# A decoder layer on eight cores: index sums further behind, causal bias on GpSimd, and a new order of some weights, ones and inverses

## The edit

Sums in the index stage run four steps behind the scores instead of two, with a ring of six ReLU tiles instead of four, and the row copies and statistics follow two steps later. The causal bias of the 14 diagonal blocks is added by GpSimd, with a bias tile made once, instead of by VectorE. The memory values' weights (`vm`) take weight buffer 0 and are loaded right after the memory keys' (`km`); the memory queries' weights (`qm`) take buffer 1 and come last, and the latent queries' temporaries lie in buffer 0. The ones beside the latent values are set in four pieces between the casts instead of in one piece behind them. The casts of the latent weights wait for steps 56, 84 and 112 of the first attention's 144. In the latent attention the inverses of blocks 0 and 2 of the second group of queries go to ScalarE.

```diff
+        def held_back(gen, waits):
+            for wait in waits:
+                yield 0.0
+                pool.wait_ge(wait[0], wait[1])
+                next(gen)
...
-             "ckv": (win_d, C_CKV, 288, GK_NORM, 1), "km": (wmem_d, 0, 512, GK_MEM, 1), "vm": (wmem_d, 512, 512, GK_MEM, 1),
-             "qm": (win_d, C_QM, 512, GK_NORM, 0)}
+             "ckv": (win_d, C_CKV, 288, GK_NORM, 1), "km": (wmem_d, 0, 512, GK_MEM, 1), "vm": (wmem_d, 512, 512, GK_MEM, 0),
+             "qm": (win_d, C_QM, 512, GK_NORM, 1)}
...
-            NR = 4
-            rt = [scr[:, r * 1024:(r + 1) * 1024].rearrange("p (h k) -> p h k", h=2) for r in range(NR)]
+            NR = 6
+            rt = [(scr[:, r * 1024:(r + 1) * 1024] if r < 4 else maskT[:, 14336 + (r - 4) * 1024:14336 + (r - 3) * 1024]).rearrange("p (h k) -> p h k", h=2) for r in range(NR)]
...
-            LAGI = 3
+            LAGS = 4
+            LAGI = LAGS + 1
...
+            cfar = maskT[:, 16384:16512]
+
+            def pool_diagonals():
+                yield -1.0
+                n = pl_inc(pool.tensor_scalar(out=cfar, in0=cbig[:], scalar1=1e26, scalar2=None, op0=ALU.mult))
+                pool.wait_ge(pl.s, n)
+                for i in reversed(TILES):
+                    b = last_block[i]
+                    yield min(4 * b + 3 + LAGI + 4, LI) / LI
+                    pool.wait_ge(ix_row.s, b + 1)
+                    diagonal = row(i)[:, i * 128:(i + 1) * 128]
+                    pool.tensor_tensor(out=diagonal, in0=diagonal, in1=cfar, op=ALU.add)
...
-                for n in range(0, NS + 2, 2):
+                for n in range(0, NS + LAGS, 2):
...
-                    if n >= 2:
-                        pe_sum(n - 2)
-                        pe_sum(n - 1)
+                    if n >= LAGS:
+                        pe_sum(n - LAGS)
+                        pe_sum(n - LAGS + 1)
...
-                            dve.scalar_tensor_tensor(out=row(i)[:, i * 128:(i + 1) * 128], in0=cbig[:, :], scalar=1e26, in1=row(i)[:, i * 128:(i + 1) * 128], op0=ALU.mult, op1=ALU.add)
...
-                part(load_stage(["ckv"])), meanwhile=(banks[0], 12))
+                part(({"sp": ckv_load["sp"], "pool": held_back(ckv_load["pool"], [(at_pv.s, at_pv.b + n) for n in (56, 84, 112)])}, nothing)), meanwhile=(banks[0], 12))
...
-            spare = [wb[1][:, k, :].bitcast(F32).rearrange("p (h d) -> p h d", h=8) for k in range(6)]
+            spare = [wb[0][:, k, :].bitcast(F32).rearrange("p (h d) -> p h d", h=8) for k in range(6)]
...
-                        pool.memset(vbu[:, :, :, 64:128], 1.0).then_inc(ones_set.s, 1)
-                        yield 1.0
+                        for k in range(4):
+                            yield 0.15 + 0.15 * k
+                            pool.memset(vbu[:, 4 * k:4 * k + 4, :, 64:128], 1.0).then_inc(ones_set.s, 1)
...
-                        part(ones_stage(), 2.0, 3.0), meanwhile=(pairs[0][:, 1, :], 5))
+                        part(ones_stage()), meanwhile=(pairs[0][:, 1, :], 5))
...
-                        part(load_stage(["km"], [... three gate blocks ...]), 0.0, 0.35), part(load_stage(["qm", "vm"]), 0.36, 1.0), ...
+                        part(load_stage(["km", "vm"], [... three gate blocks ...]), 0.0, 0.5), part(load_stage(["qm"]), 0.55, 1.0), ...
...
-                run(part(attention_stage(..., lambda step: step[0] >= 1 and step[:2] != (3, 3), ...
+                run(part(attention_stage(..., lambda step: step[0] >= 2 and step[:2] != (3, 3) or step[0] == 1 and step[1] % 2 == 1, ...
```

More of the change, by code:

```diff
@@ L1494, in build_program @@
             nothing = lambda: None
-            run(part(({"pool": pool_signs(), "pe": pe_index(), "act": act_rows_then_deviation(), "dve": dve_index()}, nothing)),
+            run(part(({"pool": pool_diagonals()}, nothing), None, None), part(({"pool": pool_signs(), "pe": pe_index(), "act": act_rows_then_deviation(), "dve": dve_index()}, nothing)),
                 part(load_stage(["va", "za"], [(win_d[0:1024, C_G + dc * 128:C_G + (dc + 1) * 128], 8, 128, gw[:, dc], GK_NORM, gate_w if dc == 7 else None, None) for dc in range(8)]), 0.1, 0.95), meanwhile=(banks[0], 13))
@@ L1542, in build_program @@
                            [keep[:, 3072 + 512 * k:3584 + 512 * k] for k in range(2)], [keep[:, 4096 + 512 * k:4608 + 512 * k] for k in range(2)])
+            ckv_load, _ = load_stage(["ckv"])
             run(part(attention_stage(None, pair_steps, pair_scores(lambda h: qaT[(h % 2) * 64:(h % 2) * 64 + 64, h // 2, :], lambda h: kaT[(h % 2) * 64:(h % 2) * 64 + 64, h // 2, :]),
                                      pair_values(vau), causal_span, 64 ** -0.5, mask_A, yT[0], memory=part_memory, begin_busy=4)),
-                part(load_stage(["ckv"])), meanwhile=(banks[0], 12))
+                part(({"sp": ckv_load["sp"], "pool": held_back(ckv_load["pool"], [(at_pv.s, at_pv.b + n) for n in (56, 84, 112)])}, nothing)), meanwhile=(banks[0], 12))
         es_mask.close()
@@ L2060, in build_program @@
                         part(load_stage([], [(win_d[0:1024, C_G + 1024 + dc * 128:C_G + 1024 + (dc + 1) * 128], 8, 128, fw[dc], GK_NORM, fl_w if dc == 3 else None, None) for dc in range(4)]), 1.0, 1.1),
-                        part(ones_stage(), 2.0, 3.0), meanwhile=(pairs[0][:, 1, :], 5))
+                        part(ones_stage()), meanwhile=(pairs[0][:, 1, :], 5))
                 with ExitStack() as ps_:
                     run(part(tables_stage([(CQB, SQB, 8, 16, G_QNB)]), 0.7, 0.75), part(latent_heads_stage(ps_, ckvT, wukv, 2, True, kbT, GC_KB, None, krope, krss, vbu)),
-                        part(load_stage(["km"], [(win_d[0:1024, C_G + 1024 + (4 + k) * 128:C_G + 1024 + (5 + k) * 128], 8, 128, fw2[k], GK_NORM, fl_w if k == 2 else None, None) for k in range(3)]), 0.0, 0.35), part(load_stage(["qm", "vm"]), 0.36, 1.0), part(memory_stage(ps_, qbT[:, 2, 0:1024].rearrange("p (a d) -> p a d", a=2), [k.rearrange("p i d -> p (i d)").rearrange("p (h d) -> p h d", h=4) for k in (krsq, kr_b)])),
+                        part(load_stage(["km", "vm"], [(win_d[0:1024, C_G + 1024 + (4 + k) * 128:C_G + 1024 + (5 + k) * 128], 8, 128, fw2[k], GK_NORM, fl_w if k == 2 else None, None) for k in range(3)]), 0.0, 0.5), part(load_stage(["qm"]), 0.55, 1.0), part(memory_stage(ps_, qbT[:, 2, 0:1024].rearrange("p (a d) -> p a d", a=2), [k.rearrange("p i d -> p (i d)").rearrange("p (h d) -> p h d", h=4) for k in (krsq, kr_b)])),
                         part(latent_queries_begin(cqT, wuq, (17.5 / 20, 18.5 / 20), [[(bh_free.s, bh_free.b + 14), (bh_v.s, bh_v.b + 16)], [(bh_free.s, bh_free.b + 15)]]), None, None),
@@ L2071, in build_program @@
             with ExitStack() as pt:
-                run(part(attention_stage(pt, pair_steps, pair_scores(lambda h: qbT[0:96, h, :], lambda h: kbT[0:96, h, :], True), crossed_values(vbu), causal_span, 96 ** -0.5, lambda step: None, yT[1], True, lambda step: step[0] >= 1 and step[:2] != (3, 3), z_ld[0], begin_busy=3)), part(heads_begin("qm", [pairs[0], pairs[1]], hT, 2.0, [(at_p.s, at_p.b + len(pair_steps) - 1), (at_p.s, at_p.b + len(pair_steps))]), None, None), part(fetch_stage(0, zb_d[:, :, :], yT[1][:]), -1.0, -0.9), part(fetch_stage(1, zm_d[:, :, :], yT[2][:])))
+                run(part(attention_stage(pt, pair_steps, pair_scores(lambda h: qbT[0:96, h, :], lambda h: kbT[0:96, h, :], True), crossed_values(vbu), causal_span, 96 ** -0.5, lambda step: None, yT[1], True, lambda step: step[0] >= 2 and step[:2] != (3, 3) or step[0] == 1 and step[1] % 2 == 1, z_ld[0], begin_busy=3)), part(heads_begin("qm", [pairs[0], pairs[1]], hT, 2.0, [(at_p.s, at_p.b + len(pair_steps) - 1), (at_p.s, at_p.b + len(pair_steps))]), None, None), part(fetch_stage(0, zb_d[:, :, :], yT[1][:]), -1.0, -0.9), part(fetch_stage(1, zm_d[:, :, :], yT[2][:])))
         wg = ring(es, "wg", [128, 3, 8, 128], BF16, 2)
```

## The program it belongs to

```python
h = rms_norm(x, g_norm); proj = h @ w_in          # (2048, 1024) @ (1024, 7912), then split
# branch A: an indexer picks 256 keys for each query
dots  = einsum('bqhc,bsc->bhqs', q_i, k_i) * 64 ** -0.5       # 8 index heads of 64
index = einsum('bhqs,bqh->bqs', relu(dots), w_i * 8 ** -0.5)
index = where(causal, index, -1e30);  _, idx = top_k(index, 256)
o_a   = softmax attention of q_a over the keys idx, 8 heads of 64
# branch B: latent attention, 8 heads, 64 + 32 rotary dims, values of 64
q_b = rms_norm(c_q) @ w_uq;  k_nope, v_b = split(rms_norm(c_kv) @ w_ukv)
o_b = dense causal softmax attention
# branch M: 4 heads of 128 over 256 memory tokens
k_m, v_m = split(rms_norm(mem) @ w_mem_kv);  o_m = softmax(q_m k_m) v_m
ys = (o_a * silu(z_a), o_b * silu(z_b), o_m * silu(z_m))
x = x + (sum of sigmoid(gate_n) * (ys_n @ w_branch_n)) @ w_out
```

## The kernel as it stood

| | before |
|---|---|
| time, median of 3 runs | 1230.49 us (1223.82 to 1230.75) |
| the profiled execution, own time | 1229.65 us |
| its span on the slowest core | 1228.4 us (cores 1217.4 to 1228.4) |
| TensorE busy | 1086.2 us, 88% |
| VectorE busy | 892.4 us, 73% |
| ScalarE busy | 868.2 us, 71% |
| GpSimd busy | 347.1 us, 28% |
| chain that ended last | TensorE 58%, VectorE 11%, ScalarE 10%, issue 9%, DMA 6%, GpSimd 4% |

### One profiled run, no edit

One profiled execution on the slowest core, in us unless ns is written; L12 is line 12 of the kernel. 1 busy time (PEld: TensorE's weight loads), 2 busy tenths in 40 slices (PEclk: granted clock), 3 DMA queues, 4 the chain that ended last, 5 costly groups with the idle time before them and its releaser, 6 DMA issues.

```text
span 1228.4 us, 23268 instructions; the slowest of 8 cores (1217.4 to 1228.4 us)
## 1 busy us (share of the span) xinstructions
PE 1086.2 (88%) x6664; PEld 490.5 (40%) x6664; DVE 892.4 (73%) x1323; ACT 868.2 (71%) x1377; POOL 347.1 (28%) x633
## 2 busy tenths in 40 slices
PE   2888888999998998889997978888999968999998
PEld 1542333444443442222373434443433423444444
DVE  6768888999999658777765846639765547878634
ACT  3767887999996668999864746697999585444300
POOL 3343333354445661000035445600000200222200
PEclk9999999999999998999998989999999999999999
DMA  8513321134556701000034831130000402766796
GB/s 224 170 35 73 73 69 36 37 101 126 150 149 170 134 18 39 1 1 2 2 69 110 235 115 61 53 138 1 1 1 1 137 2 62 221 196 186 211 313 236
DMA packets 158091, 121.56 MB, mean 99 GB/s; under 512 B 36496, under 2 KB 131856, under 8 KB 157712
## 3 DMA queue, kind: packets, MB, share of 16 engines
q1 hardware_dynamic: 141552, 90.18, 27.9%
q10 hardware_dynamic: 16416, 29.89, 7.2%
HBM read 87.34 MB, written 28.31 MB: 94 GB/s over the span
## 4 chain that ended last, share of the span: by engine, by line
PE 58%; DVE 11%; ACT 10%; issue 9%; DMA 6%; POOL 4%; PEldq 1%; SPq 1%; ACTq 1%; POOLq 0%; DVEq 0%; PEld 0%
PE bank L330 37%; PE bank L1107 7%; PE bank L1121 4%; ACT sb_keep L1033 3%; DMA sb_stg<-w_in 2%; DVE sb_keep L1338 2%; PE bank L1130 2%; PE bank L1299 2%; PE bank L1285 2%; DMA sb_stg<-w_mem 2%; POOL sb_wb L279 1%; PE bank L1132 1%; ACT sb_pT L1033 1%; DMA sb_stg<-w_uq 1%; DVE sb_bhss L1801 1%
## 5 line engine op out<-in xcount | busy, mean ns | idle before, releaser
L330 PE MATMUL bank<-sb_wb,sb_hT 128*128 128x512 bf16 (+3 forms) x1024 | 191.7, 342 | 6.8 <-ACT sb_hT L419 3.3
L1439 DVE TENSOR_SCALAR_CACHE_REDUCE sb_keep<-sb_irow,sb_bmid 128x384 bf16<-128x384 f32 (+2 forms) x144 | 169.8, 1247 | 2.2 <-POOL sb_bmid L1402 0.5
L1033 ACT ACTIVATE sb_pT<-bank 128x1024 bf16<-128x1024 f32 (+1 forms) x160 | 149.1, 979 | 15.0 <-PE bank L1107 7.7
L1033 ACT ACTIVATE sb_keep<-bank 128x1024 bf16<-128x1024 f32 (+1 forms) x144 | 131.4, 1003 | 5.2 <-PE bank L1107 5.0
L330 PEld LDWEIGHTS bank<-sb_wb,sb_hT 128*128 128x128 bf16 x1024 | 91.9, 99 | 92.3 <-issue 14.7
L1044 DVE TENSOR_TENSOR sb_keep<-sb_keep,sb_maskT 128x1024 bf16<-128x1024 bf16 (+3 forms) x160 | 97.2, 633 | 36.8 <-ACT sb_keep L1033 36.8
L279 POOL TENSOR_TENSOR sb_wg<-sb_stg,sb_gk 128x1024 bf16<-128x1024 f32 x9 | 17.5, 1945 | 274.3 <-DMA sb_stg<-w_in 173.5
L279 POOL TENSOR_TENSOR sb_wb<-sb_stg,sb_gk 128x1024 bf16<-128x1024 f32 (+1 forms) x42 | 78.7, 1878 | 51.4 <-DMA sb_stg<-w_in 33.8
L1321 ACT ACTIVATE sb_keep<-bank 128x1024 bf16<-128x1024 f32 (+3 forms) x86 | 76.7, 917 | 23.1 <-PE bank L1285 21.8
L1107 PE MATMUL bank<-sb_qbT,sb_kbT 96*128 96x512 bf16 (+3 forms) x320 | 84.9, 348 | 8.5 <-ACT sb_pT L1033 5.8
L330 PE MATMUL bank<-sb_yT,sb_wbn 128*128 128x512 bf16 x384 | 88.8, 379 | 0.4 <-PEq L80 0.4
(11 more groups left out here) (266 smaller groups left out, 2141.9 us busy)
## 6 DMA issues: line engine op xcount, KB each, us to landing
sb_stg<-w_in SPq DMA_DIRECT2D x57, 512.0 KB, 5.2
sb_keep<-x SPq DMA_DIRECT2D x16, 512.0 KB, 5.2
ga<-sb_maskT SPq DMA_DIRECT2D x32, 256.0 KB, 2.6
out<-sb_oo ACTq DMA_DIRECT2D x32, 256.0 KB, 5.9
sb_hg<-ga ACTq DMA_DIRECT2D x29, 256.0 KB, 4.2
sb_hr<-gb ACTq DMA_DIRECT2D x25, 256.0 KB, 4.7
sb_stg<-w_br SPq DMA_DIRECT2D x24, 256.0 KB, 4.3
sb_wb<-x SPq DMA_DIRECT2D x17, 256.0 KB, 9.0
```

What stands on the lines that cost most here:

```text
L330: inst = pe.matmul(ps_ap, lhsT=lhs_of(kc), rhs=rhs_of(kc), start=(kc == 0), stop=(kc == kch - 1))
L1033: act.activation(out=pT[n % NP][:, :, lo:hi], in_=pairs[n % 2][:, :, lo:hi], func=AF.Exp, scale=float(scale)).then_inc(at_p.s, 1)
L1439: dve.tensor_scalar(out=jv[r][:, 0:(i + 1) * 128], in0=row(i), scalar1=mid[:, c:c + 1], scalar2=0.0, op0=ALU.is_ge, op1=ALU.add, accum_out ...
```

## On the chip

The kernel now needs 1.5% less time.

| | before | after |
|---|---|---|
| time, median | 1228.69 us (4 runs, 1223.82 to 1230.75) | 1206.66 us (4 runs, 1204.79 to 1207.62) |
| ratio after / before | | 0.9845, 95% interval 0.9816 to 0.9875 |
| span of the slowest core, profiled | 1228.4 us | 1203.6 us |
| spans of all cores, profiled | 1217.4 to 1228.4 us | 1197.5 to 1203.6 us |

The kernel is 1.5% faster. In the profiled executions the spans of the cores also lie closer together, 11.0 us from the fastest to the slowest before and 6.1 us after, but that does not show an effect of the change, as in the other three executions of the changed kernel it was 7.7 to 10.9 us.

What follows compares the result with a forecast made beforehand. Four stretches had different limits: near-balanced engines in the index stage, TensorE's waits around the latent keys, VectorE's inverses, early casts. Terms 7 + 3 + 6 + 1 + 0.5 = 17.5 us, taken as 16 off 1230.5: 1214.5 us, range 1206 to 1225.

Steps and rivals of the forecast that it cites:

- Index stage: Index stage: sums four steps behind lose most of 9.2 us of waits, VectorE loses the diagonal adds; 7 us for both.
- Order of the weights: Around the latent keys: TensorE's 6.6 us wait for the memory values' weights ends with casts four earlier; 6 us.
- Ones in pieces: Around the latent keys: ones in pieces between earlier casts mostly hide, easing TensorE's 5.6 us barrier wait for GpSimd; 3 us.
- Inverses: Latent attention: inverses of two blocks move from VectorE to ScalarE, which is busy itself; 1 us.
- Casts held back: Start of the first attention: holding the latent casts back takes out 2 us of casts at most; 0.5 us.
- What would come back as other waits: Whole kernel: some of the 17.5 us sum returns as other waits, so only 16 us is taken off.
- The feared slower outcome: Index stage: adds and signs queue behind GpSimd's weight casts, sums wait, query weights come late; about 1240 us, slower 0.05.

## Afterwards

### Why the prediction held, and which of its steps did not

The forecast was 1214.5 us (1206 to 1225) and faster by over 1%; the kernel took 1206.7 us, 1.5% less than before. That lies at the lower edge of the range: three terms were too small and two too large. The gain is the end of two queues on the path of TensorE, each worth about 8 us, and of two smaller ones.

The main cause is twofold. First, the index stage fell from 120.2 to 112.2 us. TensorE's sums no longer wait for their ReLUs, since they run four steps behind the scores, and VectorE, rid of the adds, is in time for the scores. Second, TensorE's wait for the memory values' weights (4.7 to 8.3 us on every core) is gone: the stage of the latent keys fell from 65.3 to 57.1 us, and with the order of the weights and their buffers alone put back it took 65.7 us again and the whole kernel 1216.1 us, 9.5 us more.

- **Index stage, forecast 7 us, measured 8.0.** The step said that sums far enough behind find their ReLU done, that scores take part of the wait over, and that the adds taken from VectorE help a little. The size was nearly right, but that the adds are only a help was not: with the short lag put back alone the stage took 117.2 us, with the adds put back on VectorE alone 117.9 us. Singly the move of the adds gains 3.0 us and the longer lag 2.3 us, together 8.0. The sums' waits fell from 9.2 to 0.7 us with both. With the lag alone the waits moved to the scores (19.3 us against 11.1 us before), 13.6 us of them ended by VectorE's ReLUs. The forecast also took TensorE as working 102 us of 115 us; that adds up two groups whose matmuls overlap, and they cover 92.5 us. The sum thus left out half of the gain: sums with no wait between them overlap more, so that scores and sums cover 88.2 us after, and their idle time fell from 20.3 to 16.3 us.
- **Order of the weights, forecast 6 us, measured 8.2 us in the stage and 9.5 us in the kernel.** The mechanism was right, the term too small. I took the wait of 6.6 us and let other waits take some back. None did; the wait is 7.1 us on the median core, and what I had only mentioned, the low clock, came on top: in the kernel with the old order a core that waited 9.4 us took 3.57 us for the next eight matmuls, and 1.89 us for eight of the same shape a little later; the kernel before shows the same 3.57 and 1.89 us. The granted clock was 0.77 in the 15 us around that wait in the kernel before, which mixes the levels of 1.2 and 2.4 GHz. The Trainium skill says in "TensorE: Matmul & The Clock Gate", Part 1, that the low level is the default and that activity releases it; the two durations, a factor of 1.9 apart, agree.
- **Ones in pieces, forecast 3 us, measured 0.8 us in the kernel, which is not clear of noise.** The step took TensorE's wait of 5.6 us at the barrier from the slowest core and called it the kernel's. Before the change only cores 3, 4 and 5 waited there, by 2.3, 4.2 and 5.6 us (12.8, 14.4 and 16.3 us from one stage to the next against 8.2 to 9.0 on the others), since their last load landed late; on the others the 3.5 us of ones fitted in front of the barrier. But cores 3, 4 and 5 were also the three slowest of that execution, and the time is the slowest core's. With the ones in one piece again the median core took 9.9 us there against 8.3 us, two cores took 12.3 and 13.4 us, and these two were the slowest. That the ones are worth more than noise in the whole time is not shown.
- **Inverses, forecast 1 us, measured 3.3 to 3.5 us in the stage.** This term was furthest too small. I set ScalarE's own load against the gain. VectorE needs 8.9 us for a block there (two inverses of 3.35 us and three products), four blocks in a row, and TensorE's matmuls of values waited 4.7 us for it; with every second block on ScalarE 0.8 us are left. With the two inverses put back alone the attention took 152.7 us instead of 149.4 us. Of this 1.3 us show in the whole time (1208.0 us against 1206.7 us); where the rest went is open, as whole times are not that sharp.
- **Casts held back, forecast 0.5 us, measured nothing.** With the casts at once the kernel took 1206.7 us as well. The first attention is 0.6 us shorter on half of the cores with early casts and 2.0 us longer on one, 146.2 us at the median against 146.4 us; so its fall from 147.0 us in the kernel before is not shown to come from this part. The step held only that casts at the start of the attention are in the way; those held back are too, where they fall.
- **What would come back as other waits, forecast 1.5 us: too little came back to be told from nothing.** The shorter stages gained 20.9 us, the median span of the cores 20.4 us. The feared slower outcome, sums waiting for GpSimd's signs, did not come: GpSimd does the 14 adds in 0.43 us each, and sums wait 0.7 us in all.

Single parts of the whole time are near the resolution: undone one by one, lag, bias, order, ones, inverses and casts gave 4.2, 4.5, 9.5, 0.8, 1.3 and 0.0 us by medians, and only that of the order has an interval of its ratio apart from the changed kernel's. The stage durations carry the others.

### What to carry to other kernels

Where three engines are near balance and wait for each other, judge a longer lag and a lighter engine together: each alone left most of the wait in place or moved it (2.3 and 3.0 us), both took 8.0 us. Do not add up the busy times of two groups on one engine whose instructions overlap. Look at one wait on all cores before it enters a sum: a wait of 5.6 us on the slowest core stood on three of eight and was worth 0.8 us, while one of 6.6 us stood on all eight and was worth 9.5 us. A single long wait of TensorE for weights can be cleared by loading first what is needed first, and here cost more than its length, because the matmuls behind it started at the low clock.

### What was not expected of the hardware

- VectorE and GpSimd held each other up in SBUF. Four products of bf16 tiles on VectorE, which elsewhere take 0.69 us for one and 1.10 us for three, took 5.03 us while GpSimd made two casts in 4.06 us (1.9 us each when alone). The Trainium skill, "SBUF — State Buffer", section "SBUF: two separate sides", calls the port pair they share an exclusive lock; the 3.2 us lost within 4.06 us of casts agree.
- The causal add took VectorE 451 ns on average in the kernel before for the rows in one buffer and 1293 ns for the two in the other, and 762 ns on core 3 of the kernel with the bias put back; GpSimd took 423 to 428 ns for each of the 14. The spread comes from GpSimd's casts and not from the buffer. In the two kernels that add on VectorE, over all cores, the 66 adds with GpSimd idle took 269 to 281 ns; the 158 that met a running cast took 274 to 1735 ns, and every one over 450 ns (149 of them) ended 145 to 149 ns after the cast that ran as it started. Here is the first add of the kernel before on core 5; the second of the two casts ends at 102.60 + 3.75 = 106.35 us:

```profile
104.76 1.73 DVE L1349 SCALAR_TENSOR_TENSOR sb_keep<-sb_cbig,sb_keep 128x128 f32<-128x128 bf16 x1
102.60 3.75 POOL L279 TENSOR_TENSOR sb_wb<-sb_stg,sb_gk 128x1024 bf16<-128x1024 f32 x2
```

So about half of the 8.0 us of adds that the forecast took from VectorE was waiting for casts (14 of 0.28 us are 3.9 us).

- The sums, which use half of the array's columns, lose more by a short stop between them than the stop itself: with a wait of 0.26 us between two pairs the next scores started 1.00 us after the first pair, without it 0.56 us; over the stage the medians are 0.97 us with a wait of 0.23 us and 0.55 us without. Whether matmuls over all columns do the same was not measured.
